# Two transformer-like blocks on one core: banks of three tiles and the order of small steps in the MLP

**Profile.** One profiled execution on the slowest core, in us unless ns is written; L12 is line 12 of the kernel. 1 busy time (PEld: TensorE's weight loads), 2 busy tenths in 40 slices (PEclk: granted clock), 3 DMA queues, 4 the chain that ended last, 5 costly groups with the idle time before them and its releaser, 6 DMA issues.

```text
span 935.9 us, 13428 instructions
## 1 busy us (share of the span) xinstructions
PE 922.4 (99%) x5050; PEld 751.6 (80%) x5050; DVE 673.6 (72%) x1179; ACT 483.0 (52%) x880; POOL 99.8 (11%) x106
## 2 busy tenths in 40 slices
PE   9999999999999999999999999999999999999997
PEld 7778777777898777777778889987888888888865
DVE  6658759888759787866655742979556957766798
ACT  6455346355556355554544224577556345535644
POOL 2003203330030000000001213000000000000013
PEclk9999999999999999999999999999999999999999
DMA  7222112112323312221222354520731443073012
GB/s 250 93 88 69 46 51 84 49 46 81 104 98 120 133 46 65 67 76 55 68 68 68 94 199 158 180 91 23 248 90 46 178 137 91 23 248 90 22 46 91
DMA packets 25744, 90.72 MB, mean 97 GB/s; under 512 B 3024, under 2 KB 3984, under 8 KB 25424
## 3 DMA queue, kind: packets, MB, share of 16 engines
q1 hardware_dynamic: 24864, 85.04, 27.6%
q10 hardware_dynamic: 576, 4.49, 1.3%
q0 software_dynamic: 240, 0.33, 0.1%
HBM read 85.65 MB, written 4.19 MB: 96 GB/s over the span
## 4 chain that ended last, share of the span: by engine, by line
PE 78%; DVE 14%; ACT 4%; issue 3%; DMA 1%; SPq 0%; DVEq 0%; ACTq 0%
PE PB L446 13%; PE PB L448 12%; PE PB L447 12%; DVE wl L1557 4%; PE PB L653 4%; PE PB L1046 4%; PE PB L1047 4%; PE PB L1048 4%; PE PB L690 3%; PE PB L668 2%; PE PB L893 2%; PE PB L894 2%; PE PB L486 2%; PE PB L895 2%; PE PB L491 2%
## 5 line engine op out<-in xcount | busy, mean ns | idle before, releaser
L446 PE MATMUL PB<-hh,wh 128*128 128x512 f32 x576 | 234.9, 408 | 0.0
L448 PE MATMUL PB<-hh,wl 128*128 128x512 f32 x576 | 224.7, 390 | 0.0
L447 PE MATMUL PB<-hl,wh 128*128 128x512 f32 x576 | 224.5, 390 | 0.0
L1557 DVE TENSOR_TENSOR wl<-raw,wh 128x1024 fp32r<-128x1024 f32 (+2 forms) x114 | 144.4, 1267 | 68.4 <-ACT wh L1069 67.8
L1069 ACT ACTIVATE wh<-raw 128x1024 fp32r<-128x1024 f32 (+2 forms) x114 | 116.4, 1024 | 69.4 <-PE PB L491 14.0
L446 PEld LDWEIGHTS PB<-hh,wh 128*128 128x128 f32 x576 | 108.1, 188 | 27.9 <-issue 6.2
L448 PEld LDWEIGHTS PB<-hh,wl 128*128 128x128 f32 x576 | 108.1, 188 | 23.4
L447 PEld LDWEIGHTS PB<-hl,wh 128*128 128x128 f32 x576 | 108.3, 188 | 22.7 <-issue 1.9
L1236 ACT ACTIVATE S<-S,sm 128x256 f32<-128x256 f32 (+3 forms) x96 | 50.6, 528 | 105.0 <-DVE sm L1660 80.7
L1069 ACT ACTIVATE wh<-AR 128x1024 fp32r<-128x1024 f32 x56 | 59.0, 1058 | 58.0 <-PE PB L1048 52.7
L1557 DVE TENSOR_TENSOR wl<-AR,wh 128x1024 fp32r<-128x1024 f32 x56 | 70.1, 1259 | 11.0 <-ACT wh L1069 11.0
(11 more groups left out here) (398 smaller groups left out, 1827.5 us busy)
## 6 DMA issues: line engine op xcount, KB each, us to landing
AR<-in_dn SPq DMA_DIRECT2D x40, 512.0 KB, 4.6
raw<-in_upe SPq DMA_DIRECT2D x28, 512.0 KB, 3.6
raw<-in_w2g SPq DMA_DIRECT2D x16, 512.0 KB, 3.4
raw<-in_w1e SPq DMA_DIRECT2D x10, 512.0 KB, 3.4
raw<-in_w1q SPq DMA_DIRECT2D x8, 512.0 KB, 3.5
raw<-in_woab SPq DMA_DIRECT2D x8, 512.0 KB, 3.5
raw<-in_w2e SPq DMA_DIRECT2D x5, 512.0 KB, 4.0
raw<-in_w1c SPq DMA_DIRECT2D x4, 512.0 KB, 3.5
```

The source lines that it names most:

```text
L446: e.matmul(bank[:], a[:, col(k)], xa[:, k, :], start=k == 0, stop=False)
L447: e.matmul(bank[:], a[:, col(k)], xb[:, k, :], start=False, stop=False)
L448: i = e.matmul(bank[:], b[:, col(k)], xa[:, k, :], start=False, stop=k == 7)
L1557: e.tensor_tensor(wl[c % 3][:, 0:n], raw_of(c), wh[c % 3][:, 0:n].bitcast(F32), ALU.subtract).then_inc(*up("lo", c))
```

**Old kernel.**

| what | us |
|---|---|
| median of 3 runs | 937.03 (937.03 to 937.18) |
| the profiled execution | 937.18, span 935.9 |
| TensorE matmuls busy | 922.4 (99%) |
| VectorE busy | 673.6 (72%) |
| ScalarE busy | 483.0 (52%) |
| TensorE's waits named by the trace, 611 to 660 | 0.2, one |
| the same, 660 to 780 | none |
| the same, 780 to the end | 2.2 and 1.3, all for VectorE's weight split |
| first step of `root(2)` (L1596), its reciprocal (L1600) | 0.16 at 674.96, 0.18 at 675.15 |

**Task.**

```python
x = first_block(x, ...)                    # gated recurrence, pooling, attention, projection
# second_block, up to its MLP: two attentions, gates, projection, residual
h2 = rmsnorm(x, pre_norm_mlp)              # 512 tokens x 1024
y = jnp.square(jax.nn.relu(h2 @ w_up)) @ w_down   # w_up 1024 x 4096, w_down 4096 x 1024
x = x + rmsnorm(y, post_norm_mlp)
```

**Modification.** On TensorE, tiles 5, 6, 7 of the first quarter move from banks 1, 7, 2 to banks 7, 6, 7, as in the other quarters. On ScalarE and VectorE, `mixed(0, 0)` of the first quarter comes after tile 1 and no longer after tile 2. (`mixed(0, 1)` keeps its place between tiles 3 and 4.) In the first quarter, VectorE forms `third` at tiles 4 and 5 (before: 5 and 6), `second` at tiles 6 and 7 (before: tile 7 and chunk 1), `first` at chunks 1 and 2 (before: 2 and 3). `root(2)` goes from behind chunk 13 of the first quarter to tile 1 of the second, behind that tile's `lo`.

```diff
@@ TensorE
-                    bank, before = tenant(6 + m % 2 if q else (6, 1, 7, 2)[m - 4], "re", q, m)
+                    bank, before = tenant(6 + m % 2, "re", q, m)
                     tile(upper(q, m), bank, before, hh, hl)
@@ ScalarE
                 relu(0, m)
-                if m == 2:
-                    mixed(0, 0)
+                if m % 2:
+                    mixed(0, m // 2)
             for q in range(4):
                 for m in range(4 if q == 0 else 0, 8):
                     if (q, m) != (0, 4):
                         hi(upper(q, m) + 2)
-                    if m % 2 == 0 and m:
+                    if m % 2 == 0 and m > (4 if q == 0 else 0):
                         mixed(q, m // 2 - 1)
@@ VectorE
                 hidden(0, m)
-                if m == 2:
-                    mixed(0, 0)
+                if m % 2:
+                    mixed(0, m // 2)
             for q in range(4):
                 for m in range(4 if q == 0 else 0, 8):
                     if (q, m) != (0, 4):
                         lo(upper(q, m) + 2)
                     if q and m < 2:
                         added(q - 1, 6, m)
-                    if m % 2 == 0 and m:
+                    if m % 2 == 0 and m > (4 if q == 0 else 0):
                         mixed(q, m // 2 - 1)
-                    n = m - (2 if q else 5)
+                    n = m - (4 if q == 0 else 2)
                     if n in (0, 1):
                         third(q, n)
@@
                             paired(m - 5, s)
+                    if (q, m) == (1, 1):
+                        root(2)
                     hidden(q, m)
@@
                         mixed(q, 3)
-                    if (q, n) == (0, 1):
-                        second(0, 1)
-                    if n in ((1, 2) if q else (2, 3)):
-                        first(q, n - 1 if q else n - 2)
+                    if n in (1, 2):
+                        first(q, n - 1)
                     if n in (3, 5):
                         fourth(q, (n - 3) // 2)
-                    if (q, n) == (0, 13):
-                        root(2)
```

**Predicted.** The prediction took TensorE to bound this stretch, so anything that makes it wait is paid in full. Sum: 937.0 + 1.8 (tile 6) + 4.2 (tile 1) - 0.8 (given back) = 942.2 us, range 940.2 to 943.6.

**Effect.** The edit cost 0.73% of the run time.

The changed kernel takes 943.78 us (943.4 to 944.04, 4 runs) against 937.03; the ratio is 1.0073, 95% interval 1.0055 to 1.009. Slower, as forecast, and 0.2 us above the range.

A forecast was written before the change was run, and what follows sets the result against it.

The forecast's parts named there:

- Tile 1 waits 4.2 us for `root(2)`: Second quarter, tile 1: its bank 7 is freed only after VectorE's weight split and variance step, so it starts 4.2 us later.
- Tile 6 waits 1.8 us for a Relu: First quarter, tile 6: bank 6 must wait for ScalarE's Relu of tile 4, ending near 626.0; a stall of about 1.8 us.
- 0.8 us given back by the new order of the sums: First quarter: VectorE does a sum in idle time before tile 5, its backlog ends sooner, TensorE waits about 0.8 us less.
- 0.5 from the weight copies: Weight copies gated by TensorE, 652.15 to 655.38: 3.23 us apart against 2.72 when it runs freely; 0.5 us of wait goes.
- the listed wait of 0.2: The single TensorE wait the trace names between 611 and 660 us, 0.2 us; counted as part of the saving.
- Nothing later absorbs a wait: After the stalls: no slack absorbs them, as no wait of TensorE is listed from 660 to 780 us.

**Why the direction and the waits were right and the time fell outside the range.**

The main cause is the place of `root(2)`: its first step frees the bank of the second quarter's tile 1, and it now stands on VectorE behind a weight split that itself waits for tile 0. That move alone, on the kernel before, gave 943.39 us against 937.08; the whole change gave 943.78.

- **Tile 1 waits 4.2 us for `root(2)`: right.** The trace has 4.16 us of idle time (4.4 us with the slower restart of the matmuls behind it), and the first Relu of the second quarter is followed by the next 11.50 us later instead of 5.44. With `root(2)` put back and all else changed this is 5.44 again. The wait could be read off the trace of before, from the start of the split ahead of the new place.
- **Missing from the sum: the low clock behind that wait.** The prediction priced a wait as the wait alone. In the changed kernel the matmuls behind it started 0.43 us apart instead of 0.23 until 689.4 us, with a granted clock of 0.50 from 686 to 689, the half clock of 1.2 GHz. Cost in this execution: 11.50 less 9.90, or 1.6 us; where `root(2)` was moved alone, 12.68 less 9.88, or 2.8 us. Both smaller numbers come from the same kernels with 16 added matmuls that keep TensorE at work ahead of the tile. The tile started as late as ever, and yet the full clock held. So in these traces it is the idle time that brings the clock down, not the place or the tile. This is the step that failed: the sum had no such term, and the 1.6 us put the time outside the range. That 942.2 + 1.6 gives just the 943.8 measured is partly luck. As traced the terms are 2.07 (tile 6) + 4.46 (tile 1, 9.90 less the 5.44 of before) + 1.60 (clock) - 0.84 (given back) = 7.3 us, on 937.0 some 944.3; the profiled execution of the changed kernel came to its MLP 0.74 us earlier than that of the kernel before, for which no move accounts.
- **Tile 6 waits 1.8 us for a Relu: right,** measured 1.82 (2.07 by the starts of the matmuls around it). So was its make-up: of the 1.8, 0.7 is the bank (measured with `root(2)` and the mixed step put back), and 1.1 the early mixed step, in which ScalarE sits idle for 0.96 us until VectorE's differences are done. This wait can bring the clock down too: in one profiled execution of the changed kernel with added matmuls, 1.6 us were lost behind it, in two others with the same wait nothing.
- **0.8 us given back by the new order of the sums: the size right by luck, the mechanism right in part.** TensorE was delayed at two places before, by 0.34 us at the second product and 0.50 at the fourth, and both delays are gone, 0.84 in all. The prediction counted the second one twice, as 0.5 from the weight copies and as the listed wait of 0.2, and took only about 0.1 for the rest. VectorE does make a sum in its idle time: with `root(2)` and the mixed step put back, it came to the second product's split with one sum of 1.2 us more behind it and only 0.13 us later. The 0.50 at the fourth product goes with the new order of the sums; it is gone in every kernel that has it. But the 0.34 goes only because TensorE, held up at tile 6, comes later. With `root(2)` and the banks as before, and so nothing to hold up tile 6, the early mixed step made VectorE 1.09 us late, TensorE lost 1.39 us at the second product instead of 0.34, and the stretch up to the second quarter became 0.6 us longer and not shorter.
- **Nothing later absorbs a wait: right.** From the second Relu of the second quarter to the last the time is 196.32 us before and after.

Open is the share of the low clock at tile 6 in the medians. With `root(2)` alone put back three executions took 937.8 to 938.0 us and five 939.3 to 941.0, the five with a mean granted clock lower by about 0.002, which over 937 us is about 1.9 us of clock. That fits a slow stretch, but such figures don't settle it: one execution of the changed kernel with 0.998 took 943.9 us, as long as those with 0.996. The only one of the eight with a trace, the fastest, shows full clock at tile 6.

**What to carry to other kernels.**

When a small step on a busy engine is moved, look up who takes the buffer that it frees: the step took 0.15 us, and its new place behind a split that waits for the preceding tile cost over 6. Price a wait of TensorE as its idle time, some 0.25 us for the restart, and possible slow matmuls behind it (here none behind waits of 0.7 and 1.1 us, 0 or 1.6 us behind 1.8, and 1.6 or 2.8 behind 4.2). Where a wait can't be avoided, matmuls whose results nobody reads can keep the clock up. Here 16 of them ended before the wait did and saved 2.8 us of 7.2 in that stretch.

**What was unexpected of the hardware.**

A wait of only 1.8 us was followed by matmuls at 0.43 us (granted clock 0.72 over 624 to 630 us) in one profiled execution, and by matmuls at full clock in two others, of kernels with the same program up to there. Behind the wait of 4.2 us the first three matmuls still started 0.30 and 0.24 us apart (685.45, 685.75, 685.99) in one kernel before the slow ones came; in the other they were slow from the first on (684.59, then 685.15), and the granted clock fell within the wait (0.86 from 683 to 684 us, 0.50 from 684 to 685). So where the slow stretch begins, and what it costs, differs between executions of the same wait.
